# Weight blocks laid out in memory as four sub-blocks of 4 KB runs

### What is the reference?

```python
xn = rms_norm(h, mix_norm_g[l])
proj = xn @ w_in[l]                                # 1024 x 5632
...
kv = mem_n @ w_mem_kv                              # 1024 x 1024
...
merged = (gate[:, :, 0] * (y_na @ w_branch_na[l])  # each 512 x 1024
          + gate[:, :, 1] * (y_pool @ w_branch_pool[l])
          + gate[:, :, 2] * (y_xa @ w_branch_xa[l]))
h = h + merged @ w_out[l]                          # 1024 x 1024
hn = rms_norm(h, ffn_norm_g[l])
q = (hb @ w_q).reshape(B, T, PEER_HEADS, 2, PEER_QDIM // 2)   # 1024 x 2048
...
u_sel = u[eidx]
v_sel = v[eidx]
a = jax.nn.gelu(jnp.einsum('btd,bthkd->bthk', hb, u_sel).astype(jnp.float32), approximate=False)
return jnp.einsum('bthk,bthkd->btd', (g * a).astype(hb.dtype), v_sel)
```

### What does the change do?

The array of each weight block in memory gets the shape 4 x 128 x 1024: sub-block q holds, partition after partition, the columns 1024 q to 1024 q + 1023 of every partition's 4096. The buffers on the chip hold the same as before. The DMA of a block reads it through a view with the partition first, and the buffer is seen in the same three dimensions.

```diff
+RUN = 1024
...
 def run_sync(sp, sem, mem, io):
+    def runs(rows):
+        return rows.rearrange("p (q f) -> p q f", f=RUN)
+
     def weights(*names):
         for name in names:
             n = L[name]
             if n >= RING:

                 sp.wait_ge(sem["blocks_used"], n - RING + 1)
-            sp.dma_start(mem["ring"][:, n % RING, :], io["w"][n]).then_inc(sem["w_loaded"][n % RING], 16)
+            sp.dma_start(runs(mem["ring"][:, n % RING, :]), io["w"][n]).then_inc(sem["w_loaded"][n % RING], 16)
...
     half = BLOCK // 2
-    sp.dma_start(mem["ring"][:, 0, 0:half], io["w"][0][:, 0:half]).then_inc(sem["first_half"], 16)
-    sp.dma_start(mem["ring"][:, 0, half:], io["w"][0][:, half:]).then_inc(sem["w_loaded"][0], 16)
+    q = half // RUN
+    sp.dma_start(runs(mem["ring"][:, 0, 0:half]), io["w"][0][:, 0:q]).then_inc(sem["first_half"], 16)
+    sp.dma_start(runs(mem["ring"][:, 0, half:]), io["w"][0][:, q:]).then_inc(sem["w_loaded"][0], 16)
...
-    shared = {f"w{n}": block[name] for n, name in enumerate(ORDER)}
+    shared = {f"w{n}": block[name].reshape(P, -1, RUN).transpose(1, 0, 2) for n, name in enumerate(ORDER)}
...
-    io["w"] = [io[f"w{n}"] for n in range(LOADS)]
+    io["w"] = [io[f"w{n}"].rearrange("q p f -> p q f") for n in range(LOADS)]
```

### What did one profiled run look like?

The page is one execution under the profiler, slowest core; times in us unless marked ns, Lnnn a source line. Parts: engine busy times, 40 slices in busy tenths (PEclk is TensorE's granted clock), DMA queues, the critical chain, the costliest instruction groups (busy, mean ns, idle before and its releaser), DMA issues.

```text
span 364.5 us, 2982 instructions; the slowest of 8 cores (361.0 to 364.5 us)
## 1 busy us (share of the span) xinstructions
PE 260.0 (71%) x1044; PEld 94.4 (26%) x1044; DVE 166.7 (46%) x452; ACT 56.8 (16%) x147; POOL 101.5 (28%) x119
## 2 busy tenths in 40 slices
PE   6899989999999897817755652736642756566665
PEld 2554544465434234504100010100100100000001
DVE  1313133332000311988744469944579645544443
ACT  3114201151032001112100030100300100300000
POOL 0499100000000000553754341253420653331000
PEclk9699999999999999978855565695655855655556
DMA  7999999999999999999999999999999999999970
GB/s 192 326 331 334 339 331 336 343 328 347 343 333 354 338 321 352 333 337 342 347 342 330 346 330 350 337 327 337 345 339 342 343 334 336 343 337 327 350 263 31
DMA packets 13818, 118.43 MB, mean 325 GB/s; under 512 B 1542, under 2 KB 1542, under 8 KB 2316
## 3 DMA queue, kind: packets, MB, share of 16 engines
q0 software_dynamic: 9216, 67.11, 54.1%
q1 hardware_dynamic: 4588, 51.13, 42.1%
HBM read 117.98 MB, written 0.26 MB: 324 GB/s over the span
## 4 chain that ended last, share of the span: by engine, by line
DMA 47%; PE 36%; DVE 8%; issue 5%; POOL 3%; ACT 1%; POOLq 0%; DVEq 0%
DMA ring<-in_uv,expert 38%; PE bank L207 8%; DMA ring<-in_w 7%; PE bank L435 6%; PE bank L191 6%; PE bank L176 4%; POOL ring L666 3%; PE bank L180 2%; PE bank L158 2%; PE bank L148 2%; DMA xh<-in_xh 2%; PE bank L389 1%; PE bank L281 1%; DVE memnT L687 1%; PE bank L197 1%
## 5 line engine op out<-in xcount | busy, mean ns | idle before, releaser
L435 PE MATMUL bank<-ring,select 128*64 128x512 f32 x256 | 108.3, 964 | 81.5 <-DVE select L923 81.5
L915 DVE CUSTOM_DVE_ANT_0 ring<-ring,hn 128x1024 f32<-128x1024 f32 x64 | 78.4, 1226 | 69.5 <-DMA ring<-in_uv,expert 69.3
L666 POOL DMA_INDIRECT ring<-in_uv,expert x64 | 75.1, 1174 | 104.5 <-PE bank L435 91.5
L435 PEld LDWEIGHTS bank<-ring,select 128*64 128x64 f32 x256 | 19.5, 192 | 168.8 <-DVE select L923 162.7
L600 ACT ACTIVATE gelu<-dot 128x1 f32<-128x1 f32 x64 | 12.9, 203 | 164.5 <-DVE dot L915 164.5
L640 POOL CAST early_number<-where 128x4 f32<-128x4 uint32 x1 | 0.2, 189 | 108.6 <-DVE early_first L880 108.6
L207 PE MATMUL bank<-ring,memnT 128*128 128x512 f32 x64 | 28.4, 597 | 1.0 <-DVE memnT L687 1.0
L191 PE MATMUL bank<-ring,xs 128*64 128x512 f32 x96 | 21.9, 598 | 0.1
L923 DVE TENSOR_SCALAR select<-consts,gelu,share 128x64 f32<-128x64 f32 x64 | 20.3, 317 | 1.4 <-ACT gelu L600 1.2
L389 PE MATMUL bank<-ring,hgT 128*64 128x256 f32 x128 | 15.3, 394 | 2.7 <-DMA ring<-in_w 2.7
L207 PEld LDWEIGHTS bank<-ring,memnT 128*128 128x128 f32 x64 | 11.9, 190 | 15.2 <-issue 13.8
(11 more groups left out here) (194 smaller groups left out, 233.6 us busy)
## 6 DMA issues: line engine op xcount, KB each, us to landing
ring<-in_w SPq DMA_DIRECT2D x21, 2048.0 KB, 26.8
ring<-in_w SPq DMA_DIRECT2D x2, 1024.0 KB, 11.8
mem<-in_mem SPq DMA_DIRECT2D x1, 1024.0 KB, 21.1
keysT<-in_keysT SPq DMA_DIRECT2D x1, 1024.0 KB, 31.5
ring<-in_uv,expert POOLq DMA_INDIRECT x64, 29.8
xh<-in_xh SPq DMA_DIRECT2D x1, 768.0 KB, 6.6
ffn_row<-in_ffn_row SPq DMA_DIRECT2D x1, 512.0 KB, 24.9
bias<-in_bias SPq DMA_DIRECT2D x1, 384.0 KB, 27.9
```

Of the source, the lines that this page charges most:

```text
L435: last = pe.matmul(bank[7][half * T:(half + 1) * T, :], mem["select"][:, j % NSEL, :], rows[:, D + half * HALF:D + (half + 1) * HALF], sta ...
L666: pool.indirect_dma_start(out=gather_buffer(mem, j), out_offset=None, in_=io["uv"], in_offset=bass.IndirectOffsetOnAxis(ap=mem["expert"][: ...
L915: dve.tensor_tensor_reduce(out=u, in0=u, in1=mem["hn"], scale=1.0, scalar=0.0, op0=ALU.mult, op1=ALU.add, accum_out=mem["dot"][:, j:j + 1] ...
```

### How fast was the old version?

| what | value |
|---|---|
| time, median of 3 runs | 384.71 us (371.85 to 386.64) |
| time of the profiled execution | 366.29 us |
| its span on the slowest core | 364.5 us (361.0 to 364.5 over the cores) |
| TensorE matmul busy | 260.0 us (71%) |
| VectorE busy | 166.7 us (46%) |
| GpSimd busy | 101.5 us (28%) |
| ScalarE busy | 56.8 us (16%) |
| DMA packets, bytes, mean rate | 13818, 118.43 MB, 325 GB/s |
| chain that ended last, by engine | DMA 47%, PE 36%, DVE 8%, issue 5% |

### What was expected?

The prediction took the DMA engines to bound the kernel where the change acts: bytes unchanged, 1 us for 8320 added packets, nothing removed. It forecast no change beyond 2%, 385 us, with a range from 368 to 396 us.

### Faster or slower?

Change in run time: +0.71%.

The change makes the kernel 0.7% slower: the ratio to the kernel before is 1.0071 with a 95% interval from 1.0047 to 1.0096, some 2.6 us (1.7 to 3.5). The median is 385.51 us (371.48 to 390.31, 22 runs) against 382.21 us (368.86 to 390.62, 22 runs) before. Both medians hold executions in which the cores of a die ran at a granted clock near 0.70 and which take 381 to 391 us with either kernel; the ratio leaves them out.

What follows compares the result with a forecast made beforehand.

Steps and rivals of the forecast that it cites:

- DMA engines bound the kernel and the bytes set the end: 80 to 120 and 200 to 240 us: all sixteen engines busy at 342 GB/s; the change leaves every byte, 46 MB of weights.
- Each added packet costs next to nothing, 1 us in all: Weight loads: 8320 more packets, 520 on each engine; no rate loss seen from 16 KB to 8 KB, 1 us estimated.
- two windows of the same 342 GB/s: 80 to 120 us, little but weight blocks; 200 to 240 us, only gathers of 8 KB rows: both 342 GB/s.
- The case named beside it: Weight packets: if 1% of a 16 KB packet's 767 ns were hidden, 7.7 ns per added packet, 4 us in all.
- The place a run is read from does not matter: Memory reads: scattered rows and long runs go equally fast, so place seemed not to matter and nothing is removed.
- The rival, 44 ns a packet and 408 us: Bias, 20 to 24 us: 313 GB/s, 44 ns a packet, 520 make 23 us; slower by over 2% had chance 0.24.

### Why was the prediction right, and where it missed?

The prediction was no change beyond 2%, 385 us; measured were 385.51 us and a ratio of 1.0071 (1.0047 to 1.0096), within 2% and clearly above 1. That the median came within 0.6 us of the 385 us is luck; what the change does is in the ratio.

**The main cause of the outcome is the packets' own price.** An undisturbed packet of 16 KB takes 611 ns, one of 4 KB 159 ns, so four small ones take 25 ns more, 8.3 ns for each added packet. The change adds 520 packets on each DMA engine, 4.3 us. The hardware queue, which carries the weights, took 157.9 us in place of 153.5 us on the slowest core. The dose shows that it is the packets (mean of 8 cores, packet times of the queue summed and divided by 16; rows with a star ran on one chip):

| kernel | added packets an engine | x 8.3 ns, us | hardware queue, us | over before, us |
|---|---|---|---|---|
| before; the change with 16 KB runs* | 0 | 0 | 152.3; 152.3 | 0 |
| change, expert blocks left at 16 KB* | 424 | 3.5 | 155.0 | 2.7 |
| old order in memory, gaps that keep packets of 4 KB* | 520 | 4.3 | 156.5 | 4.2 |
| the change with runs of 2 KB* | 1224 | 10.2 | 162.6 | 10.3 |
| the change; again on another chip | 520 | 4.3 | 157.2; 154.8 | 4.9; 2.5 |
| old memory, four loads a block, on that other chip | 520, and 65 small | 4.3 | 156.4 | 4.1 |

On the one chip the end moves with them: the ratios are 1.0002, 1.0048, 1.0111 and 1.032 (the last from a single execution). From chip to chip the same program's queue differs by some 2 us.

The Trainium skill (DMA: Bandwidth & Descriptors, section "Why small descriptors are slow (HBM only)") tells of a fixed overhead that every packet pays inside a DMA engine; the trace agrees, with 7 to 9 ns between packets of 4, 8 and 16 KB.

Point by point:

- *DMA engines bound the kernel and the bytes set the end.* Right in the first result and on the chip of the starred rows: with packets of 4 KB the DMA share is 1.00 from 140 to 180 us, and added DMA time reached the end. On another chip it did not hold throughout: at a granted clock of 0.90 in the weights' stretch the DMA engines of the slowest core fell idle for 4.1 us ahead of the gathers, and the change cost nothing (0.9979, 0.9941 to 1.0016). That the gap took up the packets' time is likely and not shown.
- *Each added packet costs next to nothing, 1 us in all.* **This is the step that failed**, as the size of a term: the packets took 8.3 ns each, 4.3 us. Even with that in the sum the forecast would have stayed within 2%. The 1 us was read from two windows of the same 342 GB/s, one with 16 KB packets of weights and one with 8 KB gathers. Such windows swing by more than the price (7 ns in 309 is 2%, and windows of 8 us lie between 316 and 362 GB/s). They also compare two kinds of transfer, with waits of their own: a mean of 768 ns against 611 undisturbed. The case named beside it, 1% of a 16 KB packet's 767 ns hidden in the rate, 7.7 ns and 4 us, was nearly the value.
- *The place a run is read from does not matter.* It does not make the loss. With the old order in memory and gaps that keep the packets at 4 KB (gapped rows) the loss stayed, 1.0111 (1.0076 to 1.0146). With 4 KB packets from exactly the old memory the kernel took as long as with the change on the same chip, 0.9985 against 0.9979. But the sub-blocks seem to help a little. On one chip the gapped rows were 1.9 us slower than the change, on cores with a granted clock of 0.75 or more. On another the 4 KB packets from the old memory were 1.6 us slower, as the mean of all cores. The gaps, and 0.6 us of small packets in the second pair, are a part of these that was not taken apart.
- *The rival, 44 ns a packet and 408 us,* rested on a window of 4 us from 20 to 24 us at 313 GB/s, in which the bias was said to pass. It does not: its 128 packets of 3 KB pass from 29.2 to 33.1 us of that trace, where the windows of 28 to 32 and 32 to 36 us move 338 and 342 GB/s. The window at 20 us reads 347 GB/s after the change, and packets of 3 KB take 121 ns undisturbed, in line with 8 ns. One short window was noise.

Why 2.6 us and not 4.3 reached the end in the 22 runs is not settled. With gapped rows it was 4.1 us; with the change on another chip, on its cores at 0.75 or more, 2.3 us. An order of addresses that suits the memory would fit, by the 1.6 to 1.9 us above; slack as on the chip with the lower clock is possible too. Late expert blocks were not the main part by the best estimate: with them left at 16 KB the last one's product came 10 us earlier and 1.0048 (1.0016 to 1.0080) stayed, though the lower end of that interval leaves room for a part.

### What carries over to other kernels?

Where DMA engines are never idle, count packets as well as bytes: added packets per engine times their fixed price (8.3 ns here) is time, at 4 KB still 4% of the transfer. Read that price from the most frequent time of undisturbed packets of two sizes, not from the rate of a window. Then ask whether the engines have a gap anywhere ahead of the point that sets the end, since such a gap can take the price first, as it seems to have done on the chip with the lower granted clock.

### What did the runs show of the hardware?

- The waits of a packet did not absorb its fixed price: 16 KB waited 157 ns as one packet and 166 ns as four. Packets that wait 20% of their time still paid.
- More packets make SyncE stand in its issues. Before, the load of the bias held it 0.57 us; with 4 KB packets 7.07 us (start us, length us, from the timelines of before and after):

```profile
5.69 0.57 SPq L119 DMA_DIRECT2D bias<-in_bias  x1
```

```profile
5.86 7.07 SPq L124 DMA_DIRECT2D bias<-in_bias  x1
```

  It cost no DMA time, since the DMA engines' share stayed at 1.00 from 16 to 140 us; whether loads that came later by it cost a part of the end is not settled.
- One chip granted a clock of 0.90 to 0.93 over its cores in the weights' stretch (16 to 140 us) where another granted 0.97 to 1.00 to the same program. The change, +0.7% in the first result, was worth nothing there; that the clock is the reason fits the gap in the transfers and is not shown.
